# Two RMS norms taken behind their matrix products, FFN products on GpSimd and a later token gather in a three-block forward pass

## The chip, the cores and the metric

The kernel runs on one core of one Trainium2 chip, as one launch. The metric is device time in microseconds (us), lower is better; a median of several runs is given, and beside it one profiled execution, from which all rows come. Engines: TensorE (PE, its weight loads apart as PEld), VectorE (DVE), ScalarE (ACT), GpSimd (POOL), SyncE (SP, which here only issues DMAs).

## The reference, cut to what matters

Three blocks run one after the other on x, 256 tokens of 1024 channels, all in float32. The parts that the change touches:

```python
def _expert_choice_ffn(h, w_router, b_router, w_gate, w_up, w_down):      # end of block 1, 16 experts
    aff = jax.nn.softmax(logits, axis=-1)
    gate, idx = lax.top_k(jnp.swapaxes(aff, 1, 2), cap)                   # cap = 32 tokens per expert
    xs = jax.vmap(lambda hb, ib: hb[ib])(h, idx)
    a = jnp.einsum('becd,edf->becf', xs, w_gate)
    u = jnp.einsum('becd,edf->becf', xs, w_up)
    y = jnp.einsum('becf,efd->becd', jax.nn.silu(a) * u, w_down) * gate[..., None].astype(h.dtype)
...
def second_block(...):
    ...
        x = x + rmsnorm(merged @ w_out[l], mix_post_norm[l])              # norm 6 of the kernel
        h = rmsnorm(x, ffn_pre_norm[l])                                   # norm 7
        up = causal_dwconv(h @ w_ffn_up[l], ffn_conv_w[l], ffn_conv_b[l]) # 3 taps along the tokens
        f_gate, f_val = jnp.split(up, 2, axis=-1)
        f = (jax.nn.gelu(f_gate, approximate=True) * f_val) @ w_ffn_down[l]
        x = x + rmsnorm(f, ffn_post_norm[l])                              # norm 8
...
def even_layer(hn, w_in, ...):                                            # block 3, hn = rmsnorm_3(h, gain): norm 9
    aq, ak, av, a_down, a_gate, bq, bk, bv, b_gate = split_cols(hn @ w_in, EVEN_SPLITS)
    log_a = jax.nn.log_sigmoid((a_down @ gla_w_up + gla_b_up).astype(jnp.float32)) / GLA_TAU
    oa = gla_chunked(aq, ak, av, log_a) ...
    ob = swa_attention(bq, bk, bv, sinks, rel_bias) * jax.nn.silu(b_gate)
```

An RMS norm is x * r * gain, where r is one number per token (the reciprocal of the root of the mean square) and the gain one per channel.

## The kernel before

**Layout.** Activations lie with channels on the 128 partitions and the 256 tokens along the row, eight tiles of 128 channels (`X`, `H`, `HH`). A row vector per token, such as r, is therefore a full 128x256 tile (`RS`), and a gain is one number per partition.

**Dense units.** All projections of blocks 2 and 3 are cut into units of 128 output channels. Four units (2 MB of float32) make a block of a ring of four blocks, which SP fills; a slot is loaded again once its four units are consumed. Each product is made of three passes of 8 matmuls in the rounded type fp32r, because weight and activation are each split into a high and a low part: high x high, low weight x high, high weight x low. ACT makes the high weights of a unit (`weight_high`, 128x1024), DVE the low ones (`weight_low`, in place in the ring), four units ahead. Activations are split by tile: ACT makes the high part (`split_high`), DVE the low (`split_low`). `dense_unit` issues the 24 matmuls of a unit; in the first unit of a new input (`base` given) it waits for each tile. Four PSUM banks are used in turn, so unit u starts once the bank of unit u-4 has been read (semaphore `dense_sb`).

**A norm.** ACT squares the tiles of x. PE sums them over the channels with a matmul by ones (`column_sums`), or POOL adds six of them first and PE sums the rest (`added_sums`, norms 2, 6, 8, 10, 11: `add_squares`). ACT takes the root, DVE inverts it (`norm_invert`), DVE multiplies x by r and gain tile by tile (`norm_to`), ACT and DVE split each tile, and PE starts. `add_normed` is the other use: it scales a layer's output by r and adds it to X, tile by tile, 2 DVE instructions each. While PE waits in a norm it multiplies by ones into a spare bank (`stay_awake`). Norms 6 and 7 follow each other between the last unit of block 2's output projection and the first unit of the FFN; norms 8 and 9 between the FFN and block 3. The layer before block 3's second (odd) layer already works in the other way: its first four units are multiplied on unnormalised x times gain (`RAW_HIGH`, `RAW_LOW`, `split_scaled_low`), and DVE multiplies their results by r.

**The FFN.** `vector_block2` and `scalar_block2` (lines 552 to 930) hold it. 48 up units come in pairs, gate and value. For each, ACT reads the bank and writes the convolution's first tap, DVE adds two taps (`tap`, line 910, its source the bank) with a `weight_low` between them; per pair ACT applies gelu, DVE multiplies gate by value (line 923), ACT and DVE split. 24 down units follow, three to a bank.

**Block 3's even layer.** Unit 0 is the decay's down projection; its product feeds a chain on DVE and ACT (lines 1258 to 1281: bias, log-sigmoid, scan, exponentials), whose results PE needs after unit 10. After unit 8 DVE makes eight masked copies of the queries, `BQH`, at line 1286.

**Experts.** SP streams 12 blocks of 2 MB per expert (4 gate, 4 up, 4 down). Four blocks of expert 0 (`EXTRA`) were loaded into free buffers ahead of time. Expert 0's 32 tokens are gathered first by matmuls with a selection matrix, and the products of its gate half begin. Then, for the first expert alone:

```python
                    if first:
                        gather_rest() if half else place_slots()
```

`place_slots` (behind the gate half) broadcasts the slots of experts 1 to 15 and clears two accumulator banks; `gather_rest` (behind the up half) gathers the tokens of experts 1 to 15 with 32 matmuls of 480 columns, which ACT copies out tile by tile, and clears two more. Then come the transposes of the hidden tile, the down half (`b` 8 to 11) and the product with the gates (line 1887).

## Time and profile before

| what | value |
|---|---|
| median of 3 runs | 1921.76 us (1919.69 to 1925.24) |
| the profiled execution: its time | 1920.94 us |
| its span in the trace | 1919.2 us |
| PE busy | 1516.7 us (79%) |
| DVE busy | 717.6 us (37%) |
| ACT busy | 597.2 us (31%) |
| POOL busy | 36.4 us (2%) |
| moved by DMA | 570.30 MB, mean 297 GB/s |
| mean granted TensorE clock | 0.903 |

The span runs from the first to the last instruction that the profiler recorded; the execution's own time holds 1.7 us more. A timeline row reads: start, duration, engine, line of the kernel (L...), operation, what it writes <- what it reads, shape, count, and in brackets the idle time of the engine before it and what ended that. Tiles carry the names of the buffers: `work` is the large buffer that holds most intermediates, `bank` any PSUM bank, `h_high`, `h_normed`, `squares`, `rstd` are HH, H, SQ and RS, and a name with `_rounded` is the same buffer seen as fp32r. L1521, L1922 and L2219 are the helpers for every matmul, every activation and `weight_low`.

### The profile page before, as it was taken

What the parts mean: (1) busy time and instruction counts of PE and PEld (TensorE: products, weight loads), DVE (VectorE), ACT (ScalarE), POOL (GpSimd) and SP (SyncE); (2) the same over time, 40 slices, a digit from 0 to 9 for tenths busy, and PEclk for the clock granted to TensorE, in tenths of its full rate; (3) what the DMA queues carried; (4) which work ended last, traced back from release to release, by engine and by line L of the source; (5) the groups of instructions that cost most, each with busy time, mean ns of one, the idle gap of its engine ahead of it and who ended that gap; (6) DMA issues with size and microseconds to landing.
All of it is one profiled execution on the core that took longest, in us unless ns stands there. A gap on an engine that the chain in (4) does not pass through costs nothing.

```text
span 1919.2 us, 25348 instructions
## 1 busy us (share of the span) xinstructions
PE 1516.7 (79%) x10672; PEld 1039.9 (54%) x10672; DVE 717.6 (37%) x1166; ACT 597.2 (31%) x1014; POOL 36.4 (2%) x40
## 2 busy tenths in 40 slices
PE   6999886666665656655666668999999999998897
PEld 4887831111111111111111128999998999898897
DVE  4457600000000000000000006858677886568774
ACT  5434410000000000000000005685666665455653
POOL 0000200000000000000000000000000000000101
PEclk9999897787887887888887779999999999999999
DMA  9556689999999999999999995433363545533330
GB/s 400 220 226 244 264 350 427 429 428 429 428 429 429 429 429 428 429 428 429 429 429 429 428 428 233 182 132 133 140 242 115 193 176 187 189 142 121 137 127 23
DMA packets 48611, 570.30 MB, mean 297 GB/s; under 512 B 4624, under 2 KB 10896, under 8 KB 12048
## 3 DMA queue, kind: packets, MB, share of 16 engines
q1 hardware_dynamic: 43072, 559.96, 71.0%
q10 hardware_dynamic: 5456, 9.15, 1.4%
q8 instruction: 63, 1.03, 0.2%
q14 instruction: 20, 0.16, 0.0%
HBM read 564.89 MB, written 4.19 MB: 297 GB/s over the span
## 4 chain that ended last, share of the span: by engine, by line
PE 50%; DMA 40%; DVE 6%; ACT 3%; issue 1%; POOL 0%; SPq 0%; ACTq 0%; DVEq 0%
PE bank L1521 50%; DMA ring<-in_w_gate 13%; DMA ring<-in_w_up 13%; DMA ring<-in_w_down 12%; ACT work L1922 1%; DMA ring<-in_dense 1%; DVE rstd L2163 1%; ACT weights_high_rounded L1922 1%; DVE ring_rounded L2219 1%; DMA ring<-in_w_ada 1%; ACT L1922 0%; DVE ring_rounded L2230 0%; DVE work L1336 0%; DVE small L1330 0%; DVE small L1316 0%
## 5 line engine op out<-in xcount | busy, mean ns | idle before, releaser
L1521 PE MATMUL bank<-ring,work 128*32 128x512 f32 x3008 | 481.9, 774 | 307.3 <-DMA ring<-in_w_up 126.9
L1521 PEld LDWEIGHTS bank<-ring,work 128*32 128x32 f32 x3008 | 93.2, 126 | 659.3 <-DMA ring<-in_w_up 208.5
L1922 ACT ACTIVATE work<-bank 128x256 f32<-128x256 f32 (+2 forms) x209 | 93.5, 461 | 1089.8 <-PE bank L1521 764.7
L2219 DVE TENSOR_TENSOR ring_rounded<-ring,weights_high_rounded 128x1024 fp32r<-128x1024 f32 x208 | 252.4, 1222 | 118.1 <-ACT weights_high_rounded L1922 117.8
L1922 ACT ACTIVATE weights_high_rounded<-ring 128x1024 fp32r<-128x1024 f32 x244 | 255.3, 1051 | 20.1 <-PE bank L1521 19.7
L2464 DVE TENSOR_TENSOR work<-work,bank 128x512 f32<-128x512 f32 x16 | 16.5, 1033 | 588.8 <-PE bank L1521 588.8
L1521 PE MATMUL bank<-h_high_rounded,weights_high_rounded 128*128 128x256 f32 x1264 | 192.2, 291 | 1.0 <-ACT h_high_rounded L1922 1.0
L1521 PE MATMUL bank<-h_high_rounded,ring_rounded 128*128 128x256 f32 x1264 | 173.1, 278 | 6.3 <-DVE ring_rounded L2219 4.0
L1521 PE MATMUL bank<-h_normed_rounded,weights_high_rounded 128*128 128x256 f32 x1264 | 172.1, 279 | 0.0
L1521 PEld LDWEIGHTS bank<-h_high_rounded,weights_high_rounded 128*128 128x128 f32 x1264 | 165.8, 191 | 11.1 <-issue 10.0
L1521 PEld LDWEIGHTS bank<-h_high_rounded,ring_rounded 128*128 128x128 f32 x1264 | 157.5, 189 | 7.2 <-DVE ring_rounded L2219 4.3
L1521 PE MATMUL bank<-work_rounded,weights_high_rounded 128*128 128x256 f32 x1152 | 154.7, 286 | 6.3 <-ACT work_rounded L1922 6.3
L1521 PEld LDWEIGHTS bank<-h_normed_rounded,weights_high_rounded 128*128 128x128 f32 x1264 | 159.1, 189 | 0.0
L1521 PEld LDWEIGHTS bank<-work_rounded,weights_high_rounded 128*128 128x128 f32 x1152 | 145.0, 192 | 10.1 <-ACT work_rounded L1922 5.0
L2475 DVE COPY work<-bank 128x512 f32<-128x512 f32 x16 | 11.1, 691 | 277.6 <-PE bank L1521 277.6
L1521 PE MATMUL bank<-work_rounded,ring_rounded 128*128 128x256 f32 x544 | 77.6, 286 | 0.0
L1887 PE MATMUL bank<-work 128*128 128x256 f32 x256 | 64.7, 410 | 14.4 <-DVE work L2475 14.4
L1887 PEld LDWEIGHTS bank<-work 128*128 128x128 f32 x256 | 51.4, 206 | 42.2 <-issue 34.8
L1922 ACT ACTIVATE work<-bank,params 128x256 f32<-128x256 f32 x101 | 52.4, 535 | 67.4 <-PE bank L1521 67.4
L1521 PEld LDWEIGHTS bank<-work_rounded,ring_rounded 128*128 128x128 f32 x544 | 71.4, 195 | 0.0
L1507 POOL TENSOR_TENSOR squares<-squares 128x256 f32<-128x256 f32 x30 | 30.9, 1031 | 1857.8 <-ACT squares L1922 1857.8
L1521 PE MATMUL bank<-ones 128*128 128x128 f32 x366 | 56.1, 293 | 9.4 <-DVE rstd L2163 8.0
(248 smaller groups left out, 1265.5 us busy)
## 6 DMA issues: line engine op xcount, KB each, us to landing
ring<-in_w_down SPq DMA_DIRECT2D x64, 2048.0 KB, 16.2
ring<-in_w_gate SPq DMA_DIRECT2D x63, 2048.0 KB, 16.3
ring<-in_w_up SPq DMA_DIRECT2D x61, 2048.0 KB, 16.4
ring<-in_dense SPq DMA_DIRECT2D x60, 2048.0 KB, 7.7
ring<-in_w_ada SPq DMA_DIRECT2D x12, 2048.0 KB, 13.4
work<-in_w_up SPq DMA_DIRECT2D x3, 1024.0 KB, 14.6
bias_diagonals<-work SPq DMA_DIRECT2D x2, 1536.0 KB, 8.8
ring<-in_dense SPq DMA_DIRECT2D x2, 1024.0 KB, 18.5
```

The source lines that it names most:

```text
L1507: nc.gpsimd.tensor_tensor(SQ[:, 0, :], SQ[:, 0, :], SQ[:, k, :], ALU.add).then_inc(s.squares_added, 1)
L1521: return nc.tensor.matmul(o, lhsT, rhs, start=start, stop=stop)
L1887: last = nc.tensor.matmul(B[4 + k // 2][:, (k % 2) * SEQ:(k % 2 + 1) * SEQ], YE[:, k * P:(k + 1) * P], SELT[:], start=False, stop=final an ...
L1922: return nc.scalar.activation(o, i, f, **kw)
L2163: v.reciprocal(RS[:, i % 2, :], RS[:, i % 2, :]).then_inc(s.norm_inverted, 1)
L2219: v.tensor_tensor(as_r(w), w, w_high[:, buffer, :], ALU.subtract).then_inc(s.w_low, 1)
L2464: v.tensor_tensor(HID.rearrange("p (i q) -> p q i", i=4), rows_apart(SG), rows_apart(B[1][:]), ALU.mult).then_inc(s.hid_ready, 1)
L2475: v.tensor_copy(YE[:, 512:1024], B[3][:]).then_inc(s.y_high, 1)
```

## The change

It does five things.

- **Gather.** `place_slots` moves behind expert 0's up half, `gather_rest` behind its down half, and uses banks 0 and 1; ACT and DVE follow in the same order, and DVE copies expert 1's rows after that.
- **FFN entry.** `add_normed(6)` also makes the low part of x times gain as each tile is added, ACT the high part (`raw_splits`); `dense_together` runs the first three units tile by tile on it; POOL adds the squares of norm 7. All 48 up units now run on unnormalised x.
- **FFN body.** DVE multiplies each bank by r into one of four tiles, `SCALED`; ACT and DVE take the taps from that tile, in SBUF. The product gate by value and the low split go to POOL.
- **Even layer.** The first eight units run likewise on x times gain, the first three together; DVE multiplies their results by r; POOL makes x times r for the other units, ACT and DVE split it with the gain.
- **Queries.** ACT, no longer DVE, makes the eight masked copies.

```diff
-ADDED_NORMS = (2, 6, 8, 10, 11)
+ADDED_NORMS = (2, 6, 7, 8, 9, 10, 11)
...
-        DO = tiles3(72, 8)
+        DO, SCALED = tiles3(72, 8), tiles3(72, 4)
...
             added_sums(6)
             awake_through_norm(6, B[6], 4, 4)
-            column_sums(7, spare=B[6])
-            awake_through_norm(7, B[6], 5, 2)
-
-            for u in range(2 * FT):
-                if u >= 4:
-
-                    pe.wait_ge(s.conv_step, taps_through(u - 4))
-                unit2(L_UP + u, normed, None if u else "up")
+            dense_together([(d2_block(u), u % UNITS, B[(PU2 + u) % 4], D1_UNITS + u + 1) for u in range(L_UP, L_UP + 3)],
+                           *normed, IN_AT["up"][0])
+            added_sums(7)
+            for u in range(3, 2 * FT):
+                unit2(L_UP + u, normed)
...
-            squares_of_x(s.x_ready, 2 * KT)
+            raw_splits(2 * KT, HH_plain, par("ffn_pre"))
             root(7)
-            for k in range(KT):
-                split_high(HH[:, k, :], H[:, k, :])
...
-                fn(ffn_conved(u), B[(PU2 + L_UP + u) % 4][:, 0:SEQ], ACT.Identity, scale=ffn_weight(u, 2),
-                   bias=par("ffn_conv_b", u, u + 1)).then_inc(s.dense_sb, 1)
+                act.wait_ge(s.dense_sb, PU2 + L_UP + u + 1)
+                fn(ffn_conved(u), SCALED[:, u % 4, :], ACT.Identity, scale=ffn_weight(u, 2),
+                   bias=par("ffn_conv_b", u, u + 1)).then_inc(s.tap_ready, 1)
...
-            add_normed(6, MO2)
+            add_normed(6, MO2, after=lambda k: split_scaled_low(H[:, k, :], X[:, k, :], par("ffn_pre", k, k + 1), HH_plain[:, k, :]))
             weight_low(L_UP - 1 + AHEAD2)
             norm_invert(7)
-            norm_to(7, H, X, par("ffn_pre"), HH)
+
+            def scaled(u):
+
+                unit_ready(dve, L_UP + u)
+                v.tensor_tensor(SCALED[:, u % 4, :], B[(PU2 + L_UP + u) % 4][:, 0:SEQ], RS[:, 1, :],
+                                ALU.mult).then_inc(s.dense_sb, 1)
...
-                v.scalar_tensor_tensor(out=o[:, shift:SEQ], in0=B[(PU2 + L_UP + u) % 4][:, 0:SEQ - shift],
+                v.scalar_tensor_tensor(out=o[:, shift:SEQ], in0=SCALED[:, u % 4, 0:SEQ - shift],
...
-            for k in range(FT):
-                for u in (2 * k, 2 * k + 1):
-                    tap(u, 1)
-                    weight_low(L_UP + u + AHEAD2)
-                    tap(u, 2)
-                    if u % 2 == 0 and k:
-                        split_low(FV[:, k - 1, :], UP[:, 2 * (k - 1), :])
-                dve.wait_ge(s.ffn_gelu, k + 1)
-                dve.wait_ge(s.conv_step, taps_through(2 * k + 1))
-                v.tensor_tensor(FV[:, k, :], FV[:, k, :], UP[:, 2 * k, :], ALU.mult).then_inc(s.act_full, 1)
-            split_low(FV[:, FT - 1, :], UP[:, 2 * (FT - 1), :])
+            for u in range(2 * FT):
+                scaled(u)
+                if u:
+                    tap(u - 1, 1)
+                    weight_low(L_UP + u - 1 + AHEAD2)
+                    tap(u - 1, 2)
...
-            column_sums(9, spare=B[6])
-            awake_through_norm(9, B[6], 5, 2)
+            raw_even = by_tile(as_r(EVEN_HIGH)), by_tile(as_r(EVEN_LOW))
+            dense_together([(d2_block(u), u % UNITS, B[pu3(u) % 4], D1_UNITS + u + 1) for u in range(L_EVEN, L_EVEN + 3)],
+                           *raw_even, IN_AT["even_raw"][0])
+            added_sums(9)
...
-            even(0, 1)
+            raw_even(0), raw_even(1), raw_even(2, 0, 1)
...
+            scaled(0), scaled(1)
+            weight_low(L_EVEN + AHEAD2)
+            scaled(2)
             dve.wait_ge(s.gl_mm, 1)
...
-            for i in ADDED_NORMS[1:]:
-                add_squares(i)
+            add_squares(6)
+            add_squares(7)
...
+            for k in range(FT):
+                pool.wait_ge(s.ffn_gelu, k + 1)
+                pool.wait_ge(s.conv_step, taps_through(2 * k + 1))
+                nc.gpsimd.tensor_tensor(FV[:, k, :], FV[:, k, :], UP[:, 2 * k, :], ALU.mult).then_inc(s.act_full, 1)
+                if k:
+                    ffn_low(k - 1)
...
+            pool.wait_ge(s.norm_inverted, 10)
+            for k in range(KT):
+                nc.gpsimd.tensor_tensor(H[:, k, :], X[:, k, :], RS[:, 1, :], ALU.mult).then_inc(s.act_full, 1)
...
-                    if first:
-                        gather_rest() if half else place_slots()
+                if first:
+                    place_slots()
                 pe.wait_ge(s.hid_ready, e + 1)
...
+                if first:
+                    gather_rest()
                 pe.wait_ge(s.selt_ready, e + 1)
```

The new helper issues, for each tile k, the high x high and low x high matmuls of all its units, then the high x low ones of tile k-1:

```python
            def dense_together(units, high, low, base):
                for k in range(KT + 1):
                    if k < KT:
                        pe.wait_ge(s.act_high, base + k + 1)
                        ...
                    if k:
                        pe.wait_ge(s.act_low, base + k)
```

How the instructions now stand: PE in the first expert, before. The row `work_rounded 128x480` alone is the broadcast of the slots, the one x32 the gather, the last row of `ring,work 32x512 x32` the down half.

```order
L1521 MATMUL bank<-ring,work 32x512 x8
L1521 MATMUL bank<-work_rounded 128x480
L1521 MATMUL bank<-consts,small 128x16 x2
L1521 MATMUL bank<-work 128x512 x2
L1521 MATMUL bank<-work 32x512 x8
...
L1521 MATMUL bank<-ring,work 32x512 x8
L1521 MATMUL bank<-work_rounded 128x480 x32
L1521 MATMUL bank<-work 128x512 x2
L1869 MATMUL bank<-consts,work 128x128 x4
L1521 MATMUL bank<-ring,work 32x512 x32
L1887 MATMUL bank<-work 128x256 x8
```

And in the changed kernel, the same place:

```order
L1573 MATMUL bank<-h_normed,work 32x512 x4
L1573 MATMUL bank<-ring,work 32x512 x8
L1573 MATMUL bank<-work_rounded 128x480
L1573 MATMUL bank<-consts,small 128x16 x2
L1573 MATMUL bank<-work 128x512 x2
L1942 MATMUL bank<-consts,work 128x128 x4
L1573 MATMUL bank<-ring,work 32x512 x32
L1573 MATMUL bank<-work_rounded 128x480 x32
L1573 MATMUL bank<-work 128x512 x2
L1962 MATMUL bank<-work 128x256 x8
```

The broadcast has moved from between the halves to behind the up half, the gather to behind the down half. DVE in the body of the FFN, before (L910 the taps, L2219 the low weights, L923 the product, L2150 the low split):

```order
L910 SCALAR_TENSOR_TENSOR work<-bank,params,work 128x255
L2219 TENSOR_TENSOR ring_rounded<-ring,weights_high_rounded 128x1024
L910 SCALAR_TENSOR_TENSOR work<-bank,params,work 128x254
L923 TENSOR_TENSOR work<-work 128x256
L910 SCALAR_TENSOR_TENSOR work<-bank,params,work 128x255
L2219 TENSOR_TENSOR ring_rounded<-ring,weights_high_rounded 128x1024
L910 SCALAR_TENSOR_TENSOR work<-bank,params,work 128x254
L2150 TENSOR_TENSOR work_rounded<-work,work_rounded 128x256
```

And changed (L906 multiplies a bank by r):

```order
L906 TENSOR_TENSOR work<-bank,rstd 128x256
L916 SCALAR_TENSOR_TENSOR work<-work,params 128x255
L2314 TENSOR_TENSOR ring_rounded<-ring,weights_high_rounded 128x1024
L916 SCALAR_TENSOR_TENSOR work<-work,params 128x254
L906 TENSOR_TENSOR work<-bank,rstd 128x256
```

One 128x256 instruction per unit leaves and one comes; the taps now read both tensors from SBUF.

## Rows read from the trace of the kernel before

**Rows 1.** The page: DMA rate in 40 slices, and the chain that ended last

```profile
GB/s 400 220 226 244 264 350 427 429 428 429 428 429 429 429 429 428 429 428 429 429 429 429 428 428 233 182 132 133 140 242 115 193 176 187 189 142 121 137 127 23
...
PE 50%; DMA 40%; DVE 6%; ACT 3%; issue 1%; POOL 0%; SPq 0%; ACTq 0%; DVEq 0%
```

**Rows 2.** Window over 47 up units of the FFN: busy by engine

```profile
1464.00:1595.00 131.00, 131.00 (x1128) 131.00 (x1127) 109.81 (x183) 85.27 (x140) 0.00 (x0) 1.00 0.49 177
```

**Rows 3.** Windows of 2 us, first expert: length, busy by engine, clock, DMA share, GB/s

```profile
260.00:262.00 2.00, 2.00 (x9) 1.39 (x9) 0.00 (x0) 1.52 (x3) 0.00 (x0) 1.00 0.52 205
...
266.00:268.00 2.00, 2.00 (x26) 0.54 (x20) 0.00 (x0) 0.00 (x0) 0.00 (x0) 1.00 0.00 0
268.00:270.00 2.00, 2.00 (x24) 0.63 (x20) 0.00 (x0) 0.00 (x0) 0.00 (x0) 1.00 1.02 319
```

**Rows 4.** Timeline of PE and of SP's queue, experts 0 and 1

```profile
244.22 0.48 PE L1521 MATMUL bank<-work_rounded 16*128 16x480 f32 x1
246.79 0.16 PEld L1521 LDWEIGHTS bank<-work 128*32 128x32 f32 x8 [0.76 <-issue]
253.80 7.97 PE L1521 MATMUL bank<-work_rounded 128*128 128x480 f32 x32
253.93 0.33 SPq L1428 DMA_DIRECT2D ring<-in_w_down  x1
264.95 7.07 PE L1521 MATMUL bank<-ring,work 128*32 128x512 f32 x64 [0.69 <-ACT work L1922]
267.08 2.04 SPq L1475 DMA_DIRECT2D ring<-in_w_gate  x2
276.55 1.92 PE L1521 MATMUL bank<-ring,work 128*32 128x512 f32 x16
```

**Rows 5.** Timeline, norms 6 and 7 and the first FFN units

```profile
1449.39 0.42 ACT L1922 ACTIVATE squares<-x_resid 128x256 f32<-128x256 f32 x1 [2.01 <-DVE x_resid L2205]
1449.61 0.42 DVE L2205 TENSOR_TENSOR x_resid<-x_resid,work 128x256 f32<-128x256 f32 x1
1450.28 0.42 DVE L2205 TENSOR_TENSOR x_resid<-x_resid,work 128x256 f32<-128x256 f32 x1
1458.65 0.35 PE L1521 MATMUL bank<-h_high_rounded,weights_high_rounded 128*128 128x256 f32 x1 [0.35 <-ACT h_high_rounded L1922]
1459.61 0.48 DVE L2167 SCALAR_TENSOR_TENSOR h_normed<-x_resid,params,rstd 128x256 f32<-128x256 f32 x1
1473.97 1.12 PE L1521 MATMUL bank<-h_high_rounded,weights_high_rounded 128*128 128x256 f32 x8
```

**Rows 6.** Timeline, even layer: units 0 and 9 start, the decay chain

```profile
1679.11 0.36 PE L1521 MATMUL bank<-h_high_rounded,weights_high_rounded 128*128 128x256 f32 x1 [0.35 <-ACT h_high_rounded L1922]
1690.76 0.88 DVE L1258 TENSOR_SCALAR work<-bank,params 128x256 f32<-128x256 f32 x2 [6.38 <-PE bank L1521]
1698.72 0.69 DVE L1271 TENSOR_TENSOR work<-work 128x512 f32<-128x512 f32 x1
1710.29 1.12 PE L1521 MATMUL bank<-h_high_rounded,weights_high_rounded 128*128 128x256 f32 x8
```

**Rows 7.** Groups by line: busy us, mean ns of one, idle before and releasers

```profile
L1922 ACT ACTIVATE weights_high_rounded<-ring 128x1024 fp32r<-128x1024 f32 x244 | 255.3, 1051 | 20.1 <-PE bank L1521 19.7 <-DMA ring<-in_dense 0.5
...
L2163 DVE RECIPROCAL rstd<-rstd 128x256 f32<-128x256 f32 x11 | 19.3, 1751 | 29.2 <-ACT rstd L1922 29.2
```

**Rows 8.** Timeline, POOL's additions alone and beside DVE

```profile
206.05 2.49 POOL L1507 TENSOR_TENSOR squares<-squares 128x256 f32<-128x256 f32 x1 [2.10 <-ACT squares L1922]
1442.15 0.74 POOL L1507 TENSOR_TENSOR squares<-squares 128x256 f32<-128x256 f32 x1 [2.10 <-ACT squares L1922]
1892.58 1.22 DVE L2219 TENSOR_TENSOR ring_rounded<-ring,weights_high_rounded 128x1024 fp32r<-128x1024 f32 x1
1893.20 1.20 POOL L1507 TENSOR_TENSOR squares<-squares 128x256 f32<-128x256 f32 x1 [85.36 <-ACT squares L1922]
```

**Rows 9.** Timeline of PE: the matmuls of one gate block after a wait

```profile
290.07 3.62 PE L1521 MATMUL bank<-ring,work 128*32 128x512 f32 x16 [2.76 <-DMA ring<-in_w_gate]
```

More of the change, by code:

```diff
@@ L1167, in scalar_block3 @@
             fn(flat2(37), flat2(37), ACT.Exp).then_inc(s.gl_exp, 1)
-            even(*range(4, 11))
+            raw_even(5, 6, 7), raw_even(6), raw_even(7)
+            even(8)
+            act.wait_ge(s.dense_sb, pu3(L_EVEN + 8) + 1)
+            for h in range(AH):
+                last = fn(BQH[:, h, :], BQ[:, h % 4, :], ACT.Copy, scale=con("half")[:, h // 4:h // 4 + 1])
+            last.then_inc(s.bqh_ready, 1)
+            even(9, 10)
             act.wait_ge(s.bv_tr, 1)
@@ L2190, in shifted_split, with add_normed @@
                         split_low(dst[:, k - 1, :], high[:, k - 1, :])
-            def add_normed(i, src, gain=None):
+            def add_normed(i, src, gain=None, after=None):
                 def scaled_tile(k):
```

181 lines of the change are left out of this document (123 added, 58 removed).

## The prediction

> **What bounds the kernel now.** The first view is the page. Its chain of waits is half PE and four tenths DMA, and the slices say where each rules: in slices 7 to 24 the DMA rate stands at 427 to 429 GB/s, which is the expert stage, and elsewhere it is half of that or less [rows 1]. So in the expert stage an earlier start of the stream counts and nothing else does. In blocks 2 and 3 time is PE's: over 131 us of the FFN, PE is busy for all 131, while DVE is busy for 109.81 and ACT for 85.27 [rows 2]. There only PE's gaps and its useless matmuls can be won, and DVE has 21 us of slack in 131.
>
> The second view is the timeline at three places. In expert 0 the DMA rate falls to nothing between two stretches at full rate [rows 3]: SP can't issue expert 1's first blocks before PE has consumed expert 0's down half, and PE gathers first [rows 4]. At the two double norms PE waits or multiplies by ones: x's first added tile is squared at 1449.39, the first FFN product comes at 1458.65 and unit 4 starts only at 1473.97 [rows 5]; the even layer repeats it, with its first product at 1679.11 [rows 6].
>
> **The moved gather.** The broadcast of the slots holds PE from 244.22 to 246.79, 2.6 us, ahead of the up half, and the gather starts at 253.80 [rows 4]. With both behind, the up half ends at 251.2 and the broadcast then fills to 253.8. From the gather's end (253.80 + 7.97) to the down half (264.95) pass 3.2 us [rows 4], of which two clears are left out now; the four transposes and ACT's copy remain. I take 1.5 us of it, between 1 and 3.2: the down half starts at 255.3, not 264.95. SP issued 2.1 us after that start (267.08), and the stream ran 1.4 us after the issue (268.5, from 319 of 429 GB/s in the window from 268) [rows 3, 4]. Now that would be 258.8, before the stream has drained: it drained near 261.0 (half of the window from 260 is used), and its last block, issued at 253.93, goes out 2.6 us earlier, behind what is in flight, which gives 260.3. The gap of 7.5 us closes and the drain is 0.7 us earlier: 8.2 us. Against it: the ring holds four blocks, 4.9 us each (2.1 MB at 429 GB/s), so the stream has work until 279.9. PE ends the down half at 262.4, gathers for 8.0, clears for 2, and reaches expert 1 after the 4.5 us that lay between down half and 276.55 before: 276.9, freeing a slot at 278.8, with data from 280.2. That is 0.3 late. **Gain 8**, between 6.5 and 9.5. The rest of the stream keeps its pace, so all of it arrives at the end.
>
> **The FFN's entry.** The order on DVE is now three instructions per tile instead of two. Two took 0.67 us (1449.61 to 1450.28) and the third is 0.48 long, about 0.4 in a pipelined row [rows 5]: 1.07 per tile, eight tiles, from 1449.3 to 1458. PE does nine matmuls per tile at 0.116 each (131 us over 1128) [rows 2], 1.05 us, so it keeps up and has three units done at 1458.6. The sum's two matmuls follow, and unit 3, whose bank and weights are ready, fills PE to 1462.0. Norm 7 goes on beside it: root, reciprocal at 1.75 [rows 7], then DVE's product by r, near 1462.4. Unit 4 needs that and its high weights, which ACT makes after the tap: 0.5 + 1.05 [rows 7] and the hops, 1464.3. Against 1473.97 this is 9.7 us.
>
> But POOL now adds squares beside DVE. Its addition takes 0.74 alone; beside a 1.22 us DVE instruction started at 1892.58 it took from 1893.20 to 1894.40, 0.6 after that one ended at 1893.80, and at 206.05 it took 2.49 [rows 8]. So POOL stands still while such a DVE instruction runs. Nothing in the trace shows DVE waiting for POOL; the bounds are nothing and the full 0.74. The DVE row at the entry has no gaps and reads two SBUF tiles each time. Then six additions (4.4 us) fall behind DVE's last tile, or DVE gives way for as long; either way 3.7 us are lost. I take the loss in full, because the nearest rows show it: **gain 6.0**, between 5 and 9.7. The Trainium skill ("SBUF — State Buffer", Who interferes with whom) says that a VectorE instruction with two SBUF inputs and a GpSimd instruction that reads SBUF exclude each other, the later one waiting for the whole of the earlier one. The trace agrees for POOL (1.20 instead of 0.74) and has no case of DVE waiting. By that rule the gain is the 6.0, without it 9.7.
>
> **The FFN's body.** Per unit DVE loses half a product and half a low split and gets one product by r, all 128x256: no change at 109.81 / 47 = 2.34 us against PE's 2.79 (131 / 47) [rows 2]. What changes is the taps' source. Two taps and the low weights now read two SBUF tiles, and POOL has one operation per unit, 0.74. If POOL runs beside the product by r, which reads a bank, DVE is held up by some 0.3: 2.64, still covered. If POOL shuts DVE out for its full length, it is 3.08, not covered. I take the first, but DVE starts some 4 us behind and needs the slack to recover: 0.5 us. At the hand-over to the down half the last pair passes DVE, POOL, ACT and POOL again instead of DVE and ACT; high tile 23 is due some 6.5 us after the last up unit and comes at about that: 1 us more. **Loss 1.5**, between 0 and 12.
>
> **The even layer.** The same norm, shifted by 20.46 (1679.11 less 1458.65) [rows 5, 6]: three units at 1679.0, product by r of unit 0 at 1686.6 with the POOL loss. Then PE's decay product, and unit 4 starts near 1687.8. Unit 8 would end five units later, 1701.8. The decay chain limits it: from its first DVE instruction (1690.76) to the last before the low weights (1698.72) pass 8.0 us [rows 6], and it starts at 1687.9 now, so DVE comes to the low weights of unit 7 about 0.9 late and ACT to the last two high tiles another 0.7. Unit 8 ends near 1703.4 against 1710.29 [rows 6]. **Gain 6.9**, between 0 and 8.9. POOL's eight tiles beside DVE cost the chain **1.0**, between 0 and 3. The query masks are eight instructions of about 0.42 on ACT (the length of its square [rows 5]), 3.4 us, off DVE; I cost them at nothing, as PE has two units and the transposes to do before ACT is needed, and if that cover fails it is under 2 us.
>
> **The clock.** PE now stands still for about 6 us at each entry, without matmuls by ones. After a wait of 2.8 us, 16 matmuls took 3.62 us at 290.07, where the same ones took 1.92 at 276.55 [rows 4, 9]: the engine was at the lower of its two levels (1.2, not 2.4 GHz). Such a stretch costs 1.7; once at an even chance in two places: **loss 1.7**, between 0 and 4.
>
> **The sum.** 8.0 + 6.0 + 6.9 - 1.5 - 1.0 - 1.7 = 16.7 us. The profiled execution took 1920.94, so 1904.2, say **1904**; it lay 0.8 below the median of 1921.76, so median and profile serve alike.
>
> **Rivals.**
> - *POOL and DVE don't hurt each other* (DVE takes its gaps, POOL fits in). For: DVE's slack of 16%. Against: [rows 8]. Time: 8.0 + 9.7 + 8.9 - 0.5 = 26.1, **1895**. Chance 0.25.
> - *The FFN becomes DVE's.* Each POOL operation costs DVE its 0.74: 3.08 per unit, 0.29 over PE, times 44 (48 up units less the four of the entry), is 12.8, less the 1.5 counted: **1915**. For: all but one DVE instruction of a unit reads two tiles. Chance 0.11.
> - *The even layer gives nothing*, because the decay chain is late by all that PE wins: 1904 + 6.9 = **1911**. Chance 0.07.
> - *The gather only moves the gap*: PE comes to expert 1 so late that the ring's four blocks are all in and the stream stands for as long as it was ahead: 1904 + 8 = **1912**. Against: 0.3 us late by the count above. Chance 0.05.
> - *Slower.* POOL and DVE shut each other out and every POOL operation blocks for 1.20 as in [rows 8]: 3.54 per unit, 0.75 over, times 44, is 33, less 1.5: **1936**. It decides from 0.43 us per unit upwards (19 us over 44 units), that is once POOL blocks DVE for 0.9 us per unit. Chance 0.07.
>
> The forecast keeps 0.45. The range of 1893 to 1916 takes in every case but the last, with the upper bound of the gather below 1895. A measurement of this kernel can tell 0.3% (5.8 us) from no change: faster means below 1916. The cases below that make 0.88 (part of the DVE case lies above), within 0.3% is 0.05, slower 0.07.
>
> **What would show it.** The DMA rate without a hole at 262 to 268, and everything after 300 earlier by 8. Three units of the FFN finished about 9 us after x's first tile, unit 4 starting near 1460 (1473.97 less 8 and 6). POOL's additions at the two entries longer than 0.74. PE in the FFN still busy without a gap at 2.79 per unit. Wrong would be: gaps on PE in the FFN before bank waits (DVE's case), a new hole in the DMA rate near 280, or PE waiting for kp_ready in the even layer.

## The result, and the profile after

| | before | changed |
|---|---|---|
| median | 1921.57 us (1919.69 to 1925.24, 4 runs) | 1903.87 us (1901.94 to 1906.32, 4 runs) |
| profiled execution: its time, its span | 1920.94, 1919.2 | 1903.25, 1901.4 |
| DVE busy | 717.6 us | 738.9 us |
| POOL busy | 36.4 us | 93.2 us (108 instructions) |
| granted clock, mean | 0.903 | 0.902 |

The ratio is 0.9909, with a 95% interval of 0.9896 to 0.9921: 17.7 us faster, where 16.7 were summed and 1904 forecast. The changed page, DMA rate by slice and the chain that ended last (against [rows 1]):

```profile
GB/s 399 215 227 260 266 397 429 430 428 427 430 428 428 429 428 429 427 430 428 427 430 428 428 428 230 203 109 139 174 213 159 183 178 182 173 171 126 134 125 23
...
PE 42%; DMA 40%; DVE 14%; ACT 3%; issue 1%; SPq 0%; ACTq 0%; POOL 0%; DVEq 0%; POOLq 0%
```

Slice 6 went from 350 to 397 GB/s: that is the hole in the first expert. And DVE went from 6% to 14% of the chain, a warning that the total doesn't give. The FFN shows why. Its window, busy by engine (PE, PEld, DVE, ACT, POOL, with counts), against [rows 2]:

```profile
1458.70:1580.00 121.30, 121.30 (x1042) 121.30 (x1043) 121.30 (x177) 86.33 (x135) 34.72 (x43) 1.00 0.50 179
```

And the groups by line in the FFN's body (after the bar: busy us, mean ns of one), before:

```profile
L2219 DVE TENSOR_TENSOR ring_rounded<-ring,weights_high_rounded 128x1024 fp32r<-128x1024 f32 x39 | 47.8, 1225 | 13.7 <-ACT weights_high_rounded L1922 13.7
L910 DVE SCALAR_TENSOR_TENSOR work<-bank,params,work 128x255 f32<-128x255 f32 x40 | 19.1, 477 | 0.0
```

And changed:

```profile
L2314 DVE TENSOR_TENSOR ring_rounded<-ring,weights_high_rounded 128x1024 fp32r<-128x1024 f32 x40 | 59.4, 1486 | 0.0
...
L916 DVE SCALAR_TENSOR_TENSOR work<-work,params 128x255 f32<-128x255 f32 x40 | 27.5, 688 | 0.0
```

DVE is busy for all 121.30 us, as PE is. It still has four instructions per unit; they are longer. The low weights take 1486 ns in the mean (1225 before), the first tap 688 (477).

Set side by side by marks that every trace has (the reciprocals of norms 6, 8, 10 and 11), the two traces differ like this:

| stretch | before | changed | gained |
|---|---|---|---|
| start to norm 6's reciprocal | 1446.47 | 1438.79 | 7.68 |
| norm 6 to norm 8 | 220.46 | 214.15 | 6.31 |
| norm 8 to norm 10 | 144.93 | 140.93 | 4.00 |
| norm 10 to norm 11 | 99.65 | 99.77 | -0.12 |

**Expert 0.** Timeline of PE, against [rows 4]:

```profile
250.29 0.48 PE L1573 MATMUL bank<-work_rounded 16*128 16x480 f32 x1
254.20 5.36 PE L1573 MATMUL bank<-ring,work 128*32 128x512 f32 x48 [0.69 <-ACT work L1997]
261.44 1.92 PE L1573 MATMUL bank<-ring,work 128*32 128x512 f32 x16 [1.89 <-DMA ring<-in_w_down]
263.30 7.96 PE L1573 MATMUL bank<-work_rounded 128*128 128x480 f32 x32
276.75 7.07 PE L1573 MATMUL bank<-ring,work 128*32 128x512 f32 x64
```

Two windows (length, busy by engine, clock, DMA share, GB/s), against [rows 3]:

```profile
278.00:280.00 2.00, 2.00 (x24) 0.65 (x20) 0.00 (x0) 0.00 (x0) 0.00 (x0) 1.00 0.92 311
280.00:282.00 2.00, 2.00 (x24) 0.59 (x20) 0.00 (x0) 0.00 (x0) 0.00 (x0) 1.00 0.77 295
```

The hole at 262 to 268 is gone. In its place is a dip at 278 to 282, worth (429 - 311 + 429 - 295) x 2 / 429 = 1.2 us. In windows of half a microsecond the rate falls first at 279.0. PE waited 1.89 for the last down block, with the whole gather still behind it, and expert 1's first block came free for SP only at 278.74.

**The FFN's entry and body.** Timeline of DVE, POOL and PE, first at the entry, then in a pair of the body:

```profile
1443.31 0.74 POOL L1539 TENSOR_TENSOR squares<-squares 128x256 f32<-128x256 f32 x1 [8.09 <-ACT squares L1997]
1443.33 1.00 DVE L2248 SCALAR_TENSOR_TENSOR h_normed_rounded<-x_resid,params,h_high_rounded 128x256 fp32r<-128x256 f32 x1
1444.34 0.92 POOL L1539 TENSOR_TENSOR squares<-squares 128x256 f32<-128x256 f32 x1 [0.29 <-ACT squares L1997]
1444.59 0.95 DVE L2296 TENSOR_TENSOR x_resid<-x_resid,work 128x256 f32<-128x256 f32 x1
1458.67 1.19 PE L1573 MATMUL bank<-h_high_rounded,weights_high_rounded 128*128 128x256 f32 x8 [1.76 <-ACT weights_high_rounded L1997]
...
1467.53 0.74 POOL L1557 TENSOR_TENSOR work<-work 128x256 f32<-128x256 f32 x1 [4.21 <-DVE work L916]
1467.64 0.90 DVE L916 SCALAR_TENSOR_TENSOR work<-work,params 128x255 f32<-128x255 f32 x1
1468.22 0.92 POOL L1552 TENSOR_TENSOR work_rounded<-work,work_rounded 128x256 fp32r<-128x256 f32 x1
1468.47 1.76 DVE L2314 TENSOR_TENSOR ring_rounded<-ring,weights_high_rounded 128x1024 fp32r<-128x1024 f32 x1
```

This is what the trace of before had no case of: DVE waiting for POOL. The POOL instruction that comes first keeps its 0.74, and the DVE instruction behind it takes 0.90 instead of 0.47, or 1.76 instead of 1.21. The next POOL instruction waits in its turn (0.92). They take the SBUF in turns.

How long DVE waits can be read too. When the tap begins at 1467.64, 0.63 us of POOL's instruction are left (1467.53 + 0.74 - 1467.64), and the tap is 0.43 longer than 0.47. When the low weights begin at 1468.47, 0.67 are left (1468.22 + 0.92 - 1468.47), and they are 0.55 longer. So it goes in all 62 cases of this trace in which a DVE instruction on two SBUF tensors begins while POOL runs: it is longer by what is left of POOL's, less 0.11 to 0.20 us. POOL holds DVE nearly to its own end.

**Hand-over and even layer**, timeline of PE, POOL and one product of DVE, against [rows 6]:

```profile
1589.31 0.38 PE L1573 MATMUL bank<-work_rounded,weights_high_rounded 128*128 128x256 f32 x1 [1.01 <-ACT work_rounded L1997]
...
1670.66 8.97 POOL L1565 TENSOR_TENSOR h_normed<-x_resid,rstd 128x256 f32<-128x256 f32 x8 [4.93 <-DVE rstd L2254]
...
1676.14 1.81 POOL L1565 TENSOR_TENSOR h_normed<-x_resid,rstd 128x256 f32<-128x256 f32 x2
1677.27 0.41 DVE L1272 TENSOR_TENSOR work<-bank,rstd 128x256 f32<-128x256 f32 x1
...
1684.99 1.55 PE L1573 MATMUL bank<-work_rounded,ring_rounded 128*128 128x256 f32 x8 [2.21 <-DVE ring_rounded L2314]
1686.34 1.91 PE L1573 MATMUL bank<-h_high_rounded,weights_high_rounded 128*128 128x256 f32 x8
1695.98 0.60 PE L1046 MATMUL bank<-consts,work 128*128 128x128 f32 x4
1746.05 1.85 PE L1014 MATMUL bank<-consts,work 128*128 128x128 f32 x12 [1.99 <-DVE work L1394]
```

DVE's product by r, whose source is a bank, begins at 1677.27, while two POOL instructions run to 1677.95, and keeps its 0.41. Three more DVE instructions of this stage that read a bank begin while POOL runs, and none is longer than usual. So it is the second SBUF input that counts.

PE waits once in the even layer, 2.21 us for unit 7's low weights. Behind the wait eight matmuls take 1.91 instead of 1.12, and the window from 1685 to 1689 has a mean granted clock of 0.58: most of it lies at the lower of the two levels (1.2 GHz). The same goes for the twelve matmuls behind the wait of 1.99 (L1014): from 1745 to 1749 the granted clock is 0.76. In the trace of before the same matmuls (L1005) come behind as long a wait, with a granted clock of 1.00 from 1765 to 1769:

```profile
1765.95 1.53 PE L1005 MATMUL bank<-consts,work 128*128 128x128 f32 x12 [1.98 <-DVE work L1362]
```

### The profile page after: what moved, and what is told of

Same layout as the page of the kernel before. It is cut to its first block, busy times and chain, and to the rows that moved or that the text cites. A ratio compares the mean times of both kernels' runs of the same rounds, so it can differ in the third digit from the quotient of the medians.

```text
span 1901.4 us, 25204 instructions
## 1 busy us (share of the span) xinstructions
PE 1500.5 (79%) x10536; PEld 1026.7 (54%) x10536; DVE 738.9 (39%) x1158; ACT 604.6 (32%) x1022; POOL 93.2 (5%) x108
## 4 chain that ended last, share of the span: by engine, by line
PE 42%; DMA 40%; DVE 14%; ACT 3%; issue 1%; SPq 0%; ACTq 0%; POOL 0%; DVEq 0%; POOLq 0%
PE bank L1573 41%; DMA ring<-in_w_up 13%; DMA ring<-in_w_down 13%; DMA ring<-in_w_gate 12%; DVE ring_rounded L2314 4%; DVE work L916 2%; ACT work L1997 1%; DMA ring<-in_dense 1%; DVE work L906 1%; DVE rstd L2254 1%; ACT weights_high_rounded L1997 1%; DMA ring<-in_w_ada 1%; DVE x_resid L2296 0%; ACT L1997 0%; DVE ring_rounded L2325 0%
## 5 line engine op out<-in xcount | busy, mean ns | idle before, releaser
L2314 DVE TENSOR_TENSOR ring_rounded<-ring,weights_high_rounded 128x1024 fp32r<-128x1024 f32 x208 | 264.6, 1280 | 101.3 <-ACT weights_high_rounded L1997 101.3
L1573 PE MATMUL bank<-h_high_rounded,weights_high_rounded 128*128 128x256 f32 x1200 | 182.1, 292 | 4.2 <-ACT h_high_rounded L1997 2.4
L1573 PE MATMUL bank<-work_rounded,weights_high_rounded 128*128 128x256 f32 x1280 | 173.9, 287 | 9.3 <-ACT work_rounded L1997 9.3
L1573 PE MATMUL bank<-h_high_rounded,ring_rounded 128*128 128x256 f32 x1200 | 165.3, 278 | 6.3 <-DVE ring_rounded L2314 3.9
L1573 PEld LDWEIGHTS bank<-work_rounded,weights_high_rounded 128*128 128x128 f32 x1280 | 162.1, 193 | 14.0 <-ACT work_rounded L1997 8.8
L1573 PEld LDWEIGHTS bank<-h_high_rounded,weights_high_rounded 128*128 128x128 f32 x1200 | 158.2, 192 | 13.9 <-issue 10.6
L1539 POOL TENSOR_TENSOR squares<-squares 128x256 f32<-128x256 f32 x42 | 40.3, 959 | 1677.5 <-ACT squares L1997 1677.5
L1573 PE MATMUL bank<-work_rounded,ring_rounded 128*128 128x256 f32 x608 | 87.4, 286 | 2.2 <-DVE ring_rounded L2314 2.2
L1573 PEld LDWEIGHTS bank<-work_rounded,ring_rounded 128*128 128x128 f32 x608 | 79.6, 194 | 2.4 <-DVE ring_rounded L2314 2.4
L2325 DVE TENSOR_TENSOR ring_rounded<-ring,weights_high_rounded 128x1024 fp32r<-128x1024 f32 x36 | 43.6, 1221 | 47.4 <-ACT weights_high_rounded L1997 47.2
L1573 PE MATMUL bank<-work 128*128 128x256 f32 (+7 forms) x336 | 55.1, 347 | 3.3 <-ACT work L1997 2.1
```

Of the source, the lines that this page charges most:

```text
L1539: nc.gpsimd.tensor_tensor(SQ[:, 0, :], SQ[:, 0, :], SQ[:, k, :], ALU.add).then_inc(s.squares_added, 1)
L1573: return nc.tensor.matmul(o, lhsT, rhs, start=start, stop=stop)
L2314: v.tensor_tensor(as_r(w), w, w_high[:, buffer, :], ALU.subtract).then_inc(s.w_low, 1)
L2325: v.tensor_tensor(as_r(w), w, w_high[:, unit % HIGHS, :], ALU.subtract).then_inc(s.w_low, 1)
```

## Experiments

All ran beside the kernel before on the same chip, and each ratio is to that one, with its 95% interval.

**1 and 2. The gather alone.** The kernel before with the hunks of the diff in `place_slots`, `gather_rest`, `tokens_in` and `other_slots`, nothing else. It ran twice.

> The kernel before with the moved gather alone. Theory (the stream of expert weights bounds everything up to the last expert, so an earlier start of the stream arrives whole at the end): the last product of the experts 7.65 us earlier, as in the changed kernel (1152.56 to 1144.91), and the run shorter by 7 to 8 us, 1921.6 to about 1914. Rival (part of the 7.65 is where the two traces begin, not the move; expert 0 already stood 0.9 us earlier in the changed trace): gain 6.5 to 7, about 1915. Rival (the later kernel wins its time elsewhere and a blocked stream only moves): under 2 us. The DMA windows should show no hole at 262 to 268 and a shallow one of about 1 us near 280.

> The kernel before with the moved gather alone, a second time, to settle what the move is worth. Theory A (7.65 us as the first two traces differ at the last product of the experts; the 4.0 of its first run were an execution-to-execution matter of PE's clock in expert 0): median near 1913.7, and in its profile the last expert product near 1148 with PE at the higher clock through expert 0. Theory B (the move is worth about 4 in the median, because in most executions PE runs part of expert 0 at the lower clock and the stream then waits for it again): median 1916.5 to 1917.5.

Measured: 1916.9 us over 10 runs (1907.99 to 1918.74), ratio 0.9972 (0.9959 to 0.9984), and 1914.46 over 6 (1912.04 to 1916.22), ratio 0.9968 (0.9956 to 0.9980). By the ratios the move is worth 5.4 us (3.1 to 7.9) and 6.1 us (3.8 to 8.4). Both intervals hold 7.65 and 4, so the medians don't decide between the theories; the traces tell more. Timeline of PE, first run:

```profile
263.88 3.38 PE L1521 MATMUL bank<-ring,work 128*32 128x512 f32 x16 [2.19 <-DMA ring<-in_w_down]
282.50 7.07 PE L1521 MATMUL bank<-ring,work 128*32 128x512 f32 x64
```

And a window of it (the last number is GB/s):

```profile
282.00:284.00 2.00, 2.00 (x19) 0.72 (x21) 0.00 (x0) 0.00 (x0) 0.00 (x0) 1.00 0.02 8
```

Here PE was at the lower clock in the last down block (3.38 instead of 1.92) and again behind the gather. It came to expert 1 5.7 us later than in the changed trace, and the windows from 280 to 286 are short of data worth 4 us of the stream. The last product of the experts began at 1152.93; in the second run, with less of the lower clock, at 1148.56; in the changed kernel at 1147.74; before at 1155.39. Over all ten traces with the moved gather and nothing else changed there, it lies between 1147.72 and 1152.93, with the middle near 1149. It follows PE's arrival at expert 1: the three traces with a granted clock of 1.00 from 254 to 274 start expert 1 at 276.39 to 278.06 and end at 1147.72 to 1148.00; the seven with 0.84 to 0.91 start it at 278.32 to 282.50 and end at 1148.25 to 1152.93. So the spread goes with PE's clock in expert 0, as theory B has it; why the clock falls in some executions was not tried.

**3. The change without the gather.** The changed kernel with the edit of runs 1 and 2 taken back.

> The changed kernel with the gather back in its old place; all else of the change stays. Theory A (the move is worth what the two traces show, 7.65 us): 1903.3 + 7.7 = 1911. Theory B (the move is worth what its own run gave, 4.0 us of the medians, because PE is at the lower clock in expert 0 in some executions and then reopens the hole): 1907.5. In both the DMA rate falls to nothing for 4 to 8 us between 260 and 270.

Measured: 1907.15 us over 5 runs (1906.89 to 1911.55), ratio 0.9928 (0.9915 to 0.9942). That leaves about 4 us for the gather and 14 for the rest; its own profiled execution had the experts' last product at 1157.30, which is 1.9 later than in the kernel before with the same order, so that place scatters too. The hole was back: no data from 266 to 270. With runs 1 and 2 the gather comes to 4 to 6 us, and each of the three has an interval of 2 to 4 us to either side.

**4. FFN products back on DVE.**

```diff
-            splits_elsewhere(FT)
+                    if u % 2 and u > 2: low(u // 2 - 1)
+                    elif not u % 2: product(u // 2 - 1)
...
-                nc.gpsimd.tensor_tensor(FV[:, k, :], FV[:, k, :], UP[:, 2 * k, :], ALU.mult).then_inc(s.act_full, 1)
```

> The changed kernel with the FFN's product gate by value and its low split back on DVE; POOL does nothing in the FFN's body. Theory (POOL and DVE shut each other out while both work on SBUF tiles: per pair of units the 5.50 us of DVE hold 0.44 us of a tap and 0.55 us of a low weight that are waits for POOL): DVE without POOL takes 2.26 us per unit and two more instructions per pair at 0.34 to 0.40, 2.62 us per unit against 2.75 now; taps at 0.47 and low weights at 1.22 throughout; PE still sets the pace at 2.79, and the gap of 1.01 us at the hand-over to the down half goes: 1903.9 less 1.0 to 1.3, about 1902.7. Rival (the long rows have another cause, such as three SBUF streams of DVE against ACT, and POOL's help is real): the long rows stay, DVE takes 2.75 + 0.36 = 3.1 us per unit, 0.3 over PE for 44 units, 13 us slower, about 1917.

Measured: 1903.22 us (1898.65 to 1905.30, 6 runs), ratio 0.9905 (0.9890 to 0.9920). The medians can't tell it from the changed kernel, but the trace decides between the theories. Timeline of DVE, a part of a pair:

```profile
1510.86 0.43 DVE L923 TENSOR_TENSOR work<-work 128x256 f32<-128x256 f32 x1
1511.21 0.42 DVE L906 TENSOR_TENSOR work<-bank,rstd 128x256 f32<-128x256 f32 x1
1511.54 0.47 DVE L916 SCALAR_TENSOR_TENSOR work<-work,params 128x255 f32<-128x255 f32 x1
1511.93 1.22 DVE L2320 TENSOR_TENSOR ring_rounded<-ring,weights_high_rounded 128x1024 fp32r<-128x1024 f32 x1
```

And the window:

```profile
1458.70:1580.00 121.30, 121.30 (x1043) 121.30 (x1044) 118.67 (x225) 89.49 (x137) 0.00 (x0) 1.00 0.50 179
```

DVE does 48 more instructions in the same window and is busy for less of it. None is stretched, and start to start a pair needs 5.20 us of PE's 5.58 (1510.86 to 1516.24 less a wait of 0.18). From norm 7 to norm 8 it takes 197.02 us, against 198.27: the gap at the hand-over is gone. The theory holds. One thing the run leaves out: taps that read a bank, as before, beside POOL's two instructions were not run; the product by r in the even layer says that they would not be held.

**5. A third POOL instruction per pair.** Behind the low split, in 20 pairs, an addition of two tiles of squares that nobody reads:

```diff
+                if 2 <= k < 22:
+                    nc.gpsimd.tensor_tensor(SQ[:, 1 + k % 4, :], SQ[:, 5, :], SQ[:, 6, :], ALU.add)
```

> The changed kernel with one more POOL addition of two SBUF tiles (on the free tiles of squares, read by nobody) in each of 20 pairs of FFN units, behind the low split. Theory (each such POOL instruction holds DVE by 0.44 to 0.55 us; DVE's pair takes 5.50 us against PE's 5.58): a pair with three POOL instructions takes DVE 6.0, 0.4 over PE, 20 times: 8 us slower, 1911 to 1912, with PE gaps behind waits for DVE in the FFN. Rival (the third one falls beside DVE's product by r, which reads a bank, and costs nothing, or DVE's long rows come from ACT): PE stays without a gap, under 1 us.

Measured: 1916.79 us (1909.92 to 1918.38, 8 runs), ratio 0.9967 (0.9956 to 0.9978). Timeline of POOL, DVE and, at the hand-over, PE:

```profile
1481.97 1.71 POOL L1561 TENSOR_TENSOR squares<-squares 128x256 f32<-128x256 f32 x1
1483.01 0.96 DVE L916 SCALAR_TENSOR_TENSOR work<-work,params 128x254 f32<-128x254 f32 x1
...
1600.18 0.58 PE L1575 MATMUL bank<-work_rounded,weights_high_rounded 128*128 128x256 f32 x1 [3.78 <-ACT work_rounded L1999]
```

And a window of the body (PE first):

```profile
1480.00:1520.00 40.00, 39.72 (x335) 39.13 (x334) 40.00 (x54) 24.94 (x40) 23.04 (x21) 1.00 0.56 198
```

DVE's pair takes 5.98 us (1480.50 to 1486.48). Norm 7 to norm 8 grew by 12.3 us: 5.5 before the first down product, 3.8 more in the waits at the hand-over, the rest in the down half, where the granted clock behind the wait of 3.78 is 0.50 from 1600 to 1606. The 8 us of the expectation left out that DVE's backlog is also paid at the hand-over. PE shows no gap in the body, only fewer matmuls: 335 in 40 us, where the changed kernel has 346 in the same window.

**6. The same with a copy**, `tensor_copy(SQ[:, 1 + k % 4, :], SQ[:, 5, :])`.

> As the run with one more POOL addition per pair in the FFN, but the added instruction is a copy with a single SBUF input. Theory (any POOL instruction on SBUF tiles holds DVE's two-input instructions out): DVE's pair again 6.0 us or a little less by the shorter copy, 8 us or more slower than the changed kernel. Rival (only POOL instructions with two SBUF inputs exclude DVE's): DVE's pair stays at 5.50 and nothing is lost, 1903 to 1904.

Timeline of POOL and DVE:

```profile
1481.33 1.39 POOL L1561 COPY squares<-squares 128x256 f32<-128x256 f32 x1
1482.39 0.61 DVE L916 SCALAR_TENSOR_TENSOR work<-work,params 128x254 f32<-128x254 f32 x1
```

Measured: 1905.06 us (2 runs, 1901.59 and 1908.54), ratio 0.9919 (0.9897 to 0.9941). The copy waits out DVE's low weights (1.39 long), so one SBUF input is enough to be shut out, and it holds the next tap in its turn: by 0.14, where the addition held it by 0.49. When the tap begins, 0.33 us of the copy are left (1481.33 + 1.39 - 1482.39) and 0.67 of the addition (1481.97 + 1.71 - 1483.01); less 0.19 in either case, that is the hold. The pair takes 5.64 us and norm 7 to norm 8 grew by 4.3. The rival is refuted. The theory's exclusion holds, its size doesn't: a copy is over sooner, and costs half of the 8 us.

**7. Norms 7 and 9 summed by PE.** `added_sums` becomes `column_sums`, and POOL's `add_squares(7)` and `(9)` go.

> The changed kernel with the squares of norms 7 and 9 summed by PE alone, eight matmuls by ones each instead of POOL's six additions and two matmuls. Theory (POOL's additions stretch DVE's row at the entry, two tiles per 3.16 us instead of 2.13): the additions and splits at the entries all 0.42 and 0.48 long, three units together done after about 8.9 us instead of 10.9 at each entry, PE's sum about 1 us longer, and so unit 4 of the FFN 0.8 to 1.3 us earlier counted from norm 6's reciprocal, the same in the even layer if the decay chain lets it through: 1902 to 1903. Rival (the stretch has another cause): rows stay at 0.95, each entry loses the 1 us of the longer sum: 1906.

Timeline of DVE and PE at norm 7:

```profile
1447.32 0.48 DVE L2246 SCALAR_TENSOR_TENSOR h_normed_rounded<-x_resid,params,h_high_rounded 128x256 fp32r<-128x256 f32 x1
...
1452.69 3.61 PE L1571 MATMUL bank<-squares,ones 128*128 128x256 f32 x16
```

Measured: 1902.67 us (1898.77 to 1904.94, 6 runs), ratio 0.9896 (0.9880 to 0.9912). The rows of DVE are all short, and the three units were done 8.56 us after their first product instead of 10.82: POOL had cost 2.3. But PE's sum took 3.61 instead of 1.03, not 1 us more as expected. Unit 4 starts 20.20 us after norm 6's reciprocal, against 19.88: contention shown, gain refuted, though the median falls in the theory's range.

**8. The even layer's x times r on DVE**, where POOL made it.

> The changed kernel with the eight products x times r of the even layer on DVE instead of POOL. Theory (a POOL instruction on two SBUF tiles costs DVE about 0.5 where DVE has work of the same kind, more than the 0.34 it takes DVE to do it itself; beside the eight DVE's rows were longer by about 2.2 us in all): DVE's chain ends 0.5 us later at most, all its low weights 1.22 and its splits 0.42 to 0.48 long, unit 9 within 0.6 us of its place counted from norm 8's reciprocal: 1903 to 1904.5. Rival (POOL's help is real, the long rows have another cause): the chain ends 2.7 us later, and so does unit 9: 1906 or more.

Timeline of DVE and PE:

```profile
1677.09 1.42 DVE L1282 TENSOR_TENSOR h_normed<-x_resid,rstd 128x256 f32<-128x256 f32 x4
1685.06 1.22 PE L1575 MATMUL bank<-work_rounded,ring_rounded 128*128 128x256 f32 x8 [2.26 <-DVE ring_rounded L2316]
```

Measured: 1901.27 us (1898.90 to 1904.06, 4 runs), ratio 0.9902 (0.9887 to 0.9917). From norm 8's reciprocal to the transposes behind unit 10 it takes 42.28 us, against 41.83 in run 10's trace, which has the same even layer as the changed kernel and the higher clock too: 0.45 later for eight instructions of 0.34. POOL's help there was worth under half a microsecond, as the theory has it; the median lies below the range of both and tells nothing.

**9. The masked queries on DVE.**

> The changed kernel with the eight masked copies of the queries on DVE again. Theory (DVE idles for 7.7 us before the first scores, and PE reads these copies only then; what is queued behind them are the low weights of units 12 to 14, due at 1702.1 and done at 1700.0): the low weights come 2.9 us later, PE waits about 1 us before the values' third pass: 0 to 1 us slower, 1904 to 1905. Rival (the masks on DVE cost the whole 2.9, since DVE's chain bounds the even layer): 1906.8.

Timeline of DVE and PE:

```profile
1698.82 2.18 DVE L1320 TENSOR_SCALAR squares<-work,consts 128x256 f32<-128x256 f32 x8
1700.17 0.60 PE L1046 MATMUL bank<-consts,work 128*128 128x128 f32 x4
```

Measured: 1907.16 us (1901.96 to 1907.96, 4 runs), ratio 0.9921 (0.9905 to 0.9937). The median looks like the rival's, and its trace says no: from norm 8's reciprocal to the transposes 43.00 us, against 43.04, and 140.83 to norm 10's, against 140.93. Its profiled execution lost 4.3 us in the experts. On neither engine do the masks show in the time to norm 10. Medians of four runs are not to be read to 3 us.

**10. The gather split.** Two of its eight tiles ahead of expert 0's last down block:

```diff
+                    if first and c == 3:
+                        gather_rest(0, 2)
                     block_in = expert_block(8 + c)
...
-                    gather_rest()
+                    gather_rest(2, KT)
```

> The changed kernel with two of the eight tiles of the gather ahead of the last down block of expert 0, and ACT copying these two out ahead of the low half of the result. Theory (after the change expert 0's down half waits 1.89 us for its last block while eight tiles of gather still follow, and PE comes to expert 1 about 1.3 us too late for the ring, more where PE ran at the lower clock; in the trace with the gather alone 4 us of stream are missing from 280 to 286): the gather of two tiles fills the wait, expert 1 starts 1.9 us earlier, no DMA window from 276 to 286 falls under 400 GB/s, and the time falls by 1.3 to 3 us: 1901 to 1902.5. Rival (the dip near 280 is the stream's own, with transfers changing over, and not PE's lateness): dip and time unchanged.

Timeline of PE:

```profile
260.09 2.01 PE L1573 MATMUL bank<-work_rounded 128*128 128x480 f32 x8
275.36 7.07 PE L1573 MATMUL bank<-ring,work 128*32 128x512 f32 x64
```

And a window:

```profile
278.00:280.00 2.00, 2.00 (x24) 0.61 (x20) 0.00 (x0) 0.00 (x0) 0.00 (x0) 1.00 0.98 320
```

Measured: 1899.72 us (1898.58 to 1904.97, 4 runs), ratio 0.9896 (0.9880 to 0.9912). The tiles fill the wait, expert 1 starts 1.4 us earlier, half a microsecond of the dip stays, and the experts' last product is at 1145.46, the earliest of all. So most of the dip was PE's lateness. The interval overlaps that of the changed kernel, so the gain rests on this trace.

**11. Another order in the even layer.**

```diff
             weight_low(L_EVEN + 2 + AHEAD2)
+            weight_low(L_EVEN + 3 + AHEAD2)
             dve.wait_ge(s.gl_soft, 1)
...
-            raw_even(3, 2, 3), raw_even(4, 4, 5)
+            raw_even(3, 2, 3), raw_even(4, 4, 5, 6, 7)
```

> The changed kernel with another order in the even layer alone: DVE makes the low weights of unit 7 ahead of the decay chain, those of unit 8 ahead of the low parts of tiles 2 to 5, and ACT makes high tiles 6 and 7 ahead of the decay's exponentials. Theory (the decay chain on DVE bounds units 7 and 8: PE waited 2.21 us for the low weights of unit 7 and then ran at the lower clock for 1.7 us): the wait goes, unit 9 starts 2 to 3.5 us earlier counted from norm 8's reciprocal, and PE doesn't wait for kp_ready, which came 3.5 us ahead of need: 1900.5 to 1902. Rival (what PE wins there it loses to the chain's products a little later, 1.2 us later now): unchanged at unit 11, 1903.9.

Timeline of PE:

```profile
1686.13 1.21 PE L1572 MATMUL bank<-h_high_rounded,ring_rounded 128*128 128x256 f32 x8 [0.64 <-DVE ring_rounded L2313]
1688.44 0.78 PE L1572 MATMUL bank<-h_normed_rounded,weights_high_rounded 128*128 128x256 f32 x2 [0.34 <-DVE h_normed_rounded L2247]
1694.42 1.22 PE L1572 MATMUL bank<-h_high_rounded,ring_rounded 128*128 128x256 f32 x8 [0.51 <-DVE ring_rounded L2313]
1745.50 1.53 PE L1014 MATMUL bank<-consts,work 128*128 128x128 f32 x12 [1.96 <-DVE work L1393]
```

Measured: 1901.02 us (1898.93 to 1904.49, 6 runs), ratio 0.9898 (0.9882 to 0.9914). The one wait of 2.21 became three of 1.5 together, and the transposes come 41.71 after norm 8's reciprocal, against 41.83 for the old order at the higher clock. So the order itself gave 0.1: DVE's work is the bound there, not its sequence. The clock gave the rest, 3.5 us less to norm 10 than in the changed trace. Part of that seems to come with the order: the twelve matmuls behind the transposes ran at the higher clock in both traces with the new order and in none of the nine with the old one in the changed kernel.

**12. Runs 4, 10 and 11 together.**

> Three of the edits together: product and low split of the FFN on DVE, the other order in the even layer, and the split gather. Theory (their gains lie in different stages and add): 1.3 from the hand-over, 0.5 to 2 from the even layer, 1.3 to 3 from the gather, from 1903.3: 1897 to 1900. Rival (the medians of the single edits lie within their scatter and nothing is gained but the hand-over): 1902.

Measured: 1896.22 us (1893.85 to 1899.91, 4 runs), ratio 0.9870 (0.9854 to 0.9886): faster than both kernels, 25 us below the one before by that ratio. In its trace norm 7 to norm 8 takes 197.01 and norm 8 to norm 10 137.62, as in runs 4 and 11. The split gather gave nothing in this trace: PE had a granted clock of 0.50 from 254 to 260, came to expert 1 at 278.53, and the experts' last product is at 1148.16. And 1.6 us of the trace's lead lie between norms 10 and 11, where nothing was changed (98.15 against 99.77); there the mean granted clock is 1.00 in the traces of runs 4, 8, 11 and 12, and 0.98 in the other ten.

## Why the prediction was right, term by term

- **The gather, predicted 8, between 6.5 and 9.5.** The two traces gave 7.68 to norm 6. Ratios give 4 to 6, under the range, with intervals that reach into it. PE came to expert 1 at 276.75, where 276.9 was predicted, but by luck: the prediction left out that the last down block arrives after PE (a wait of 1.89), and made up for it with a down half that starts 1.1 us too late (255.3, measured 254.20) and a way from the clears to expert 1 that is 0.85 too long. The step that was mis-sized is "0.3 late": the stream ran dry near 279.0, not at 279.9, and the dip was 1.2 us. It also took PE's full clock for granted; at the lower one the dip reached 4 us. Run 10 bears out PE's lateness, in one trace; the clock's part is read from the ten traces under runs 1 and 2 and was not tried by itself.
- **The entry, predicted 6.0, measured 7.6** (unit 4 starts 27.50 us after norm 6's reciprocal before, 19.88 now). The mechanism was right, the size was off: contention was put at 3.7, the full length of POOL's additions, and measured 2.3 in run 7; 9.7 less 2.3 would be 7.4. DVE's row at the entry has six holds of about 0.5 us. The Trainium skill ("SBUF — State Buffer", Who interferes with whom) has the exclusion, for the whole of the instruction that came first. The trace agrees in both directions; what reaches DVE is not POOL's whole 0.74, since DVE's instruction begins a little later: of the 0.63 to 0.72 us still to run then, it is 0.43 to 0.55.
- **The body and the hand-over, predicted -1.5, measured -1.3.** PE kept 2.79 per unit and the hand-over gap was 1.01. The hold was 0.5 us per unit, not 0.3, so DVE needed 2.75 of the 2.79. The step "held up by some 0.3" was too small, and the outcome hid it. The rival "the FFN becomes DVE's" was 0.04 us per unit away, and run 5 shows what lies beyond. The prediction's cover was far thinner than it said.
- **The even layer, predicted 6.9 less 1.0, measured 5.9** (48.95 to 43.04 us, norm 8 to the transposes). At the higher clock it was 7.1 (41.83). So the 5.9 agrees with the sum only because the lower clock took 1.2 of it; without it the transposes come 1.2 earlier than the sum has them. POOL's eight tiles cost 0.45 less than DVE's own would; what they cost beside none was not measured. The masks cost nothing.
- **The clock, predicted -1.7, measured about -3.** 1.2 us behind the wait of 2.21, and 1.9 between the transposes and norm 10 (95.98 us before, 97.89 now), where the twelve matmuls of L1014 start it. But the place was wrong. The prediction expected 6 us stalls at both entries, against its own sum for the entry, in which unit 3 fills PE to 1462.0 of 1464.3. Unit 3 did, PE waited 1.76 behind it, and the granted clock stayed at 1.00 at both entries. It fell behind the wait for unit 7's low weights and behind the wait at L1014, which was as long before.
- **The sum**, 16.7 predicted, 17.7 measured. Errors of the terms cancel in part: in the traces gather -0.3, entry +1.6, body +0.2, even layer +1.2 (taken at the higher clock), clock -1.4. The mechanisms of the entry, the body and the even layer were right; that the sum came within 1 us is in part luck.

The rival of no contention (1895) fell by run 7; the slower one (1936) needed 0.9 us of hold per unit and got 0.5.

## What to carry to other kernels

An instruction of 0.34 us moved from DVE to POOL cost DVE about 0.5 us of waiting, as both worked on SBUF tiles; by these rows moving is worth it only where DVE has slack or its neighbours on DVE read a bank. Look at the mean length of unchanged instructions (1225 to 1486 ns) and at DVE's share of the chain, not at PE's gaps: with 0.04 us of slack per unit nothing showed yet. Where a stream waits for PE, order PE's other work so that it fills the waits for the stream's own blocks; here that showed in one trace of two.

## What the hardware showed that was not expected

- POOL and DVE shut each other out, the later one nearly to the end of the earlier. A POOL addition held DVE's tap for 0.49 us, a POOL copy of the same tile for 0.14, as 0.67 and 0.33 us of them were left when the tap began; both had themselves waited out a DVE instruction in full (1.71 and 1.39 long). A DVE instruction with one input in a bank is not held: 0.41 at 1677.27 with POOL running.
- The twelve matmuls of L1014 (L1005 before), behind a wait of 2.0 us, took 1.53 us in all three traces with the old even layer and in both with the new order. They took 1.85 to 2.82 in all nine others with the changed even layer, at a granted clock of 0.76 around them in the changed trace; these nine have a wait of 2.2 us some 60 us earlier. The wait in front of them was the same. Why the earlier one matters, or whether it is the cause at all, was not tried.
